# Hybrid encoder layer on eight cores: kernels kept on chip, more weight homes, 384 key columns, wider FFN2 pieces

## Chip, cores and metric

The kernel runs on 8 NeuronCores of one Trainium2 chip, each core with its own 64 of the 512 tokens and without exchange between them. The metric is the device time of the slowest core in microseconds (us).

## What is computed

One layer of a hybrid encoder, float32, D = 1024, 16 meta tokens ahead of 512 tokens (T = 528):

```python
h = h + 0.5 * swiglu(rmsnorm(h, ffn1_norm), w_gate1, w_up1, w_down1)      # d_ff = 2816
q, k, v, u, g_s, g_a = split(rmsnorm(h, mix_norm) @ w_in)                 # 1024, 256, 256, 512, 1024, 1024
y_attn = windowed_gqa(q, k, v, sink)      # 16 heads of 64, 4 kv heads; |t - s| <= 128, ALiBi, meta keys global
y_ssm = ssm_branch(u, ...)                # S5: 32 groups of 16 channels, 64 complex states, both directions; GELU, GLU
h = h + (sigmoid(g_s) * (y_ssm @ w_branch_ssm) + sigmoid(g_a) * (y_attn @ w_branch_attn)) @ w_out
h = h + 0.5 * swiglu(rmsnorm(h, ffn2_norm), w_gate2, w_up2, w_down2)
out = rmsnorm(h, final_norm)[:, 16:]
```

`windowed_gqa` puts the scores of keys outside the window at -1e30, so that they add nothing to the softmax.

## The kernel before

Each core gets the tokens rotated so that its own 64 come first. FFN1, u, keys and values are computed for all 528 positions on every core; queries, gates, attention, the branch products and FFN2 for the core's own 64.

**FFN1, u, K, V.** The weights come as pieces `c` of 128 x 2048 words (1.05 MB; FFN1's down pieces 1408 words). ScalarE rounds a piece to float32r (`split_hi`, line 1224), VectorE forms the rest (`split_lo`, line 1508), and TensorE multiplies in three terms with the weights standing (`stand`, line 751) or, for V, with the tokens standing (`value_tile`, line 965: five tiles of the 528 positions, the last of 16). Pieces 0 to 37 are FFN1 (two halves of 11 gate/up and 8 down pieces), 38 and 39 are u (`C_U`), 40 K, 41 V, 42 to 53 queries and gates (`own_chunk`, six products of two pieces each, called own0 to own5), 54 the GLU weights, 55 to 60 the branch weights, 61 to 64 `w_out`, 65 to 86 FFN2's gate and up (11 blocks of two pieces), 87 to 97 its down product. From piece 42 on the tokens stand and the weights stream (`stream`, line 763; line 1182 for down): a product of 64 tokens is accumulated in two half banks, evacuated (line 1237 or 1881) and turned by TensorE (`turn`, line 772).

**Homes of the pieces.** SP alone issues the weight loads, in the order of the pieces. `slots()` gives each piece a home: 4 in `ring` from the start, 2 in `added` (open after `all_kept`), 2 in `wh_slot` (after K and after V), `x_slot` (after V), 2 in `more` after the last SSM input product, 5 in `more` after the last SSM output product, `keys_slot` after the last value product of attention: 17. A load waits (line 448) until the piece last held there is used. Since SP issues in order, a load that waits holds all later ones. With piece 48 (own3.0, home of V) SP also loads the key distances (line 451).

**SSM kernels under FFN1.** For each block i of 8 groups (4 blocks, in the order 0 to 3) the stages `ssm_slots` spread over 8 pieces make, beside FFN1's matmuls, the input kernels `w1`, the output kernels `cp` (in `kern`), the phase tables (in `sums`) and the near-diagonal kernels `toep` (rows `lags`, `lag0`, `krow`, which lie over `w1`). GpSimd stores each in DRAM (lines 670 to 679). `all_kept` waits until all have landed.

**The mixer.** After `token_rstd(1)` and `chunk_done >= C_U`, GpSimd loads the tables back, in this order: w1 of block 0, phases 0; then it waits for u regrouped (`u_in`; u goes through DRAM, lines 1358 and 1365, on ScalarE's queue), then w1 1, phases 1, cp 0, toep 0, w1 2, cp 1, toep 1, w1 3, and so on, each once its buffer is free (lines 692 to 701). TensorE's order is written out: V, own0, own1, input product of block 0 (line 995), of block 1, own2, of block 2, own3, of block 3, output product 0 (lines 1012, 1014), own4, output 1, scores of the first two head pairs, output 2, output 3; then eight head pairs: scores two pairs ahead (line 1037: two matmuls of 264 columns in two banks), values of the pair before (lines 1061, 1063), `turn_probs` (lines 1048, 1049: four tiles of 128 keys and one of 16). VectorE adds bias and distance (line 1800), takes the maximum (1803), scales (1813), copies the turned tile of 16 keys (1836); ScalarE takes the exponential (1419) and evacuates the other four tiles (1462). Scans of the SSM are VectorE's (lines 1499 to 1503, 1769).

**FFN2.** Block j holds 256 columns of gate and 256 of up; each of its two pieces (4 row tiles each) is loaded by two DMAs of 512 KB whose runs in DRAM are 256 words (1 KB):

```python
rows = raw(c).rearrange("p (k q n) -> p k q n", k=4, q=2)
weight_chunk(c, [(rows[:, :, q, :], kview(w)[:, 4 * k:4 * k + 4, j * 256:(j + 1) * 256])
                 for q, w in enumerate((ffn2_w_gate[0], ffn2_w_up[0]))])
```

ScalarE takes SiLU of the turned gate half (1479), VectorE the product (1871). The down pieces have runs of 4 KB. `final norm` and the store end the kernel.

## Time and profile before

| | us |
|---|---|
| median of 3 runs (lowest, highest) | 722.23 (720.06, 732.86) |
| the profiled execution | 726.84 |
| its span, slowest core (core 5) | 724.5 |
| spans of the eight cores | 713.4 to 724.5 |

The span is from a core's first to its last instruction; the profiled execution's time is 2.3 us more. Page and rows are of core 5, if no other is named. TensorE (PE) is busy 92% of the span, VectorE (DVE) 52%, ScalarE (ACT) 26%, GpSimd (POOL) 18%; the core moves 129.98 MB, 179 GB/s over the span. A share of the DMA engines near 1 in a window means that all 16 had a packet under way all the time. In the timeline the ends of matmuls are modelled, so starts are the better marks. Cores 0 to 3 and 4 to 7 are the two dies; their medians are 717.3 and 720.8 us.

### The profile page before, as it was taken

The page shows a single profiled execution, that of the slowest core. Times are in us where ns is not written, and L with a number is a line of the kernel's source. Part 1 is how long each engine was busy: PE and PEld are TensorE (multiplying, and loading weights), DVE is VectorE, ACT ScalarE, POOL GpSimd, SP SyncE. Part 2 cuts the span into 40 slices and gives each one's busy share as a digit, 9 for nine tenths or more (in the row PEclk, how much of TensorE's full clock was granted, in tenths as well). Part 3 has the DMA queues.
Part 4 walks back from the last instruction along what each step waited for, and adds up shares of the span by engine and source line. Part 5 has one row for each costly group of instructions (what it writes and reads, how often), then busy time and mean ns, then how long its engine had stood idle before and what let it go on. Part 6 is the DMA issues. An engine that isn't in the chain of part 4 may idle for free.

```text
span 724.5 us, 11800 instructions; the slowest of 8 cores (713.4 to 724.5 us)
## 1 busy us (share of the span) xinstructions
PE 669.6 (92%) x5033; PEld 571.0 (79%) x5033; DVE 379.3 (52%) x586; ACT 185.3 (26%) x272; POOL 130.5 (18%) x283
## 2 busy tenths in 40 slices
PE   3799989999999999999999999999896989999866
PEld 3799989999999999999999999997562354444313
DVE  3654357867595478774786655430658181322101
ACT  3435213231212132323223233111332243200000
POOL 3688952000500041000200020201201000000000
PEclk9899999999999999999999999999979899999998
DMA  7634232315446354344234354967999899999993
GB/s 208 147 75 118 67 109 73 114 55 182 118 137 175 121 147 117 102 121 152 71 113 137 108 154 123 311 141 217 306 329 326 294 307 266 279 271 285 324 357 116
DMA packets 134499, 129.98 MB, mean 179 GB/s; under 512 B 16272, under 2 KB 113552, under 8 KB 132400
## 3 DMA queue, kind: packets, MB, share of 16 engines
q1 hardware_dynamic: 116800, 100.22, 47.9%
q0 software_dynamic: 6592, 26.76, 10.6%
q10 hardware_dynamic: 11056, 2.25, 1.9%
q8 instruction: 40, 0.66, 0.4%
q14 instruction: 11, 0.09, 0.0%
HBM read 115.01 MB, written 14.19 MB: 178 GB/s over the span
## 4 chain that ended last, share of the span: by engine, by line
PE 64%; issue 13%; POOL 8%; DMA 8%; DVE 4%; ACT 1%; SPq 0%; POOLq 0%; DVEq 0%
PE PS L751 49%; DMA wh_slot<-in_w_in 5%; PE PS L763 4%; POOL prm L526 3%; DMA toep<-toep_kept 2%; PE PS L965 2%; PE PS L837 2%; DMA x_nat<-in_tokens 1%; PE PS L772 1%; PE PS L1012 1%; PE PS L818 1%; POOL prm L535 1%; POOL prm L530 1%; PE PS L1014 1%; POOL prm L539 1%
## 5 line engine op out<-in xcount | busy, mean ns | idle before, releaser
L751 PE MATMUL PS<-xh,wh 128*128 128x264 f32 x800 | 166.3, 289 | 4.8 <-DVE ring_lo L1704 3.2
L751 PE MATMUL PS<-xl,wh 128*128 128x264 f32 x800 | 164.8, 288 | 0.0
L751 PE MATMUL PS<-xh,ring_lo 128*128 128x264 f32 x800 | 164.5, 287 | 0.0
L751 PEld LDWEIGHTS PS<-xh,wh 128*128 128x128 f32 x800 | 126.2, 191 | 5.8 <-issue 3.7
L751 PEld LDWEIGHTS PS<-xl,wh 128*128 128x128 f32 x800 | 126.0, 191 | 0.0
L751 PEld LDWEIGHTS PS<-xh,ring_lo 128*128 128x128 f32 x800 | 125.6, 191 | 0.0
L1508 DVE TENSOR_TENSOR ring_lo<-ring,wh 128x2048 fp32r<-128x2048 f32 (+1 forms) x41 | 83.6, 2038 | 28.6 <-ACT wh L1224 28.4
L1224 ACT ACTIVATE wh<-ring 128x2048 fp32r<-128x2048 f32 (+1 forms) x41 | 69.6, 1697 | 58.9 <-PE PS L751 47.1
L751 PE MATMUL PS<-gh,wh 128*128 128x264 f32 x352 | 71.8, 285 | 1.3 <-issue 1.3
L751 PE MATMUL PS<-gl,wh 128*128 128x264 f32 x352 | 71.8, 285 | 0.0
L751 PE MATMUL PS<-gh,ring_lo 128*128 128x264 f32 x352 | 71.6, 284 | 0.0
L751 PEld LDWEIGHTS PS<-gh,wh 128*128 128x128 f32 x352 | 54.4, 188 | 1.7 <-issue 1.7
L751 PEld LDWEIGHTS PS<-gh,ring_lo 128*128 128x128 f32 x352 | 54.6, 189 | 0.0
L751 PEld LDWEIGHTS PS<-gl,wh 128*128 128x128 f32 x352 | 54.5, 189 | 0.0
L1309 ACT ACTIVATE t<-t 128x528 f32<-128x528 f32 x22 | 14.2, 646 | 124.3 <-DVE t L1662 124.3
L1665 DVE TENSOR_TENSOR t<-PS,rstd_b 128x528 f32<-128x528 f32 x22 | 15.4, 702 | 45.5 <-PE PS L751 45.5
L772 PEld LDWEIGHTS PS<-fold,x_area 128*128 128x128 f32 x208 | 25.9, 196 | 16.9 <-issue 6.5
L679 POOL DMA_DIRECT2D toep_kept<-w x32 | 19.1, 604 | 75.6 <-ACT w L1281 48.6
L728 POOL TENSOR_TENSOR rstd_o<-var_o,expo 128x1 f32<-128x1 f32 x2 | 1.1, 561 | 162.9 <-DVE var_o L1857 162.9
L772 PE MATMUL PS<-fold,x_area 128*128 128x64 f32 x208 | 29.1, 286 | 1.1 <-ACT x_area L1237 1.0
L1681 DVE SCALAR_TENSOR_TENSOR hT<-PS,hT 128x528 f32<-128x528 f32 x16 | 11.3, 708 | 34.2 <-PE PS L751 33.6
L1881 DVE TENSOR_SCALAR x_area<-PS,rstd_o 128x512 f32<-128x512 f32 x11 | 8.3, 751 | 35.7 <-PE PS L763 34.8
(281 smaller groups left out, 882.5 us busy)
## 6 DMA issues: line engine op xcount, KB each, us to landing
ring<-in_ffn_w_gate SPq DMA_DIRECT2D x27, 512.0 KB, 12.9
ring<-in_ffn_w_up SPq DMA_DIRECT2D x27, 512.0 KB
ring<-in_ffn_w_down SPq DMA_DIRECT2D x16, 384.0 KB
ring<-in_w_in SPq DMA_DIRECT2D x6, 1024.0 KB
ring<-in_ffn_w_down SPq DMA_DIRECT2D x16, 320.0 KB
more<-in_ffn_w_gate SPq DMA_DIRECT2D x10, 512.0 KB, 9.7
more<-in_ffn_w_up SPq DMA_DIRECT2D x10, 512.0 KB, 9.9
w_kept<-w POOLq DMA_DIRECT2D x4, 1024.0 KB, 5.3
```

The costliest lines, as they stand in the source:

```text
L526: step(pool.tensor_tensor(o, x0, x1, op))
L679: pool.dma_start(toep_dram[i, s].rearrange("c g n -> g c n"), krow[:, c0:c0 + P]).then_inc(toep_kept, 16)
L751: ins = pe.matmul(PS[:, bank + a, 0:HALF], w[:, cols], xt[:, k, a * HALF:(a + 1) * HALF], start=k == 0 and n == 0, stop=k == nk - 1 and n ...
L763: ins = pe.matmul(PS[half_of(k), bank, :], x(k), raw(c)[:, k * 512:(k + 1) * 512], start=first and k < 2, stop=last and k >= nk - 2)
L772: ins = pe.matmul(PS[:, TR_BANK[b], o:o + OWN], ev[:, b % 2, j * P:(j + 1) * P], fold[:], start=True, stop=True)
L837: pe.matmul(PS[:, banks[0], g * 2 * CH:(g + 1) * 2 * CH], kern[:, ri, g].rearrange("p i c -> p (i c)"), bb_apart[:, ri, g].rearrange("p d ...
L965: ins = pe.matmul(PS[0:cols.stop - cols.start, bank, o:o + nv], xt[:, k, cols], w[:, k * nv:(k + 1) * nv], start=k == 0 and n == 0, stop=k ...
L1224: act.activation(hi(c)[:, 0:words(c)], raw(c)[:, 0:words(c)], ACT.Copy).then_inc(w_hi, 1)
L1309: act.activation(t1[:, b], t1[:, b], ACT.Silu).then_inc(silu_done, 1)
L1508: ve.tensor_tensor(left(c)[:, 0:words(c)], raw(c)[:, 0:words(c)], as_f32(hi(c)[:, 0:words(c)]), ALU.subtract).then_inc(w_lo, 1)
L1665: ve.tensor_tensor(in_halves(t2[:, b]), pair_of(4 * b + 2), in_halves(rstd_b[:]), ALU.mult).then_inc(up_scaled, 1)
L1681: ve.scalar_tensor_tensor(out=h, in0=pair_of(down_bank(half, m)), scalar=0.5, in1=h, op0=ALU.mult, op1=ALU.add).then_inc(down_added, 1)
```

## The change

1. The blocks' kernels are made in the order 1, 2, 3, 0. `w1` and `kern` are no longer overwritten in the mixer: block 0's stay in place and are the buffers of the even blocks (`w1b[0]`, `cpb[0]`), so that block 0 has no store and no load of w1 and cp. The rows `lags`, `lag0`, `krow` have a place of their own, and the waits on stores move with them.
2. A third home in `added` (over the tables `prm`, of which only R8 lives on). SP loads pieces 42 to 44 between u's two pieces, once `all_kept` holds. 18 homes.
3. GpSimd loads phases 0, w1 1, toep 0, phases 1, cp 1 and toep 1 before it waits for u.
4. Attention takes 384 columns rather than 528: the first 192 positions, the first 16 of each of the four next stretches of 64 (a core's meta keys can only stand there), the last 128. The scores of a head pair are three matmuls in one bank, four pairs ahead; probabilities are turned in three tiles, V is three tiles of 128. The middle tile's tokens are gathered by VectorE (`xk`), their rstd by two matmuls (`rk`). The key distances are six DMAs. VectorE's copy of the tile of 16 goes.
5. FFN2's pieces hold 512 columns of gate or of up (runs of 2 KB, one DMA each), ten blocks in turn, and one block of both halves as before. SiLU and product take 256 columns at a time.

```diff
-SLOTS, ADDED, MORE = 4, 2, 6
+SLOTS, ADDED, MORE = 4, 3, 6
+MADE = [*range(1, KS), 0]
-          **{n: C_U - 1 for n in range(S_ADDED, S_HI)}, **{n: C_Q + 7 for n in range(S_MORE, S_SCAN)},
+          **{n: C_U - 4 for n in range(S_ADDED, S_HI)}, **{n: C_Q + 7 for n in range(S_MORE, S_SCAN)},
...
+            w1b = [w1[:]]
+            cpb = [kern[:].rearrange("p q g s c -> p q g (s c)")]
+            w1b.append(sb("w1b", [P, 2, GB, P], stack=s2)[:])
+            cpb.append(sb("cpb", [P, 2, GB, P], stack=s2)[:])
...
+        def score_bank(t):
+            return (0, 6, 1, 7)[t % 4]
+        def key_pieces(row):
+            blocks = row[..., AHEAD:AHEAD + BLOCKS * OWN].rearrange("p (b n) -> p b n", n=OWN)[:, :, 0:META]
+            return row[..., 0:AHEAD], blocks, row[..., T - WINDOW:T]
...
         def all_kept(eng):
-            for s in (w1_kept, cp_kept, phase_kept):
-                eng.wait_ge(s, 16 * KS)
+            for s, n in ((w1_kept, KS - 1), (cp_kept, KS - 1), (phase_kept, KS)):
+                eng.wait_ge(s, 16 * n)
             eng.wait_ge(toep_kept, 16 * CHUNK * KS)
...
             for j in (0, 1):
                 c = C_U + j
                 weight_chunk(c, [cols_of(c, t * KD * P, P, win, 0, KD, COL_U + (2 * j + t) * P) for t in (0, 1)])
+                if j == 0:
+                    for c in range(C_Q, C_Q + ADDED):
+                        own_weights(c)
...
-            for j in range(UP2):
+            for j in range(UP2 - 1):
                 for k in (0, 1):
                     c = C_UP2 + 2 * j + k
-                    rows = raw(c).rearrange("p (k q n) -> p k q n", k=4, q=2)
-                    weight_chunk(c, [(rows[:, :, q, :], kview(w)[:, 4 * k:4 * k + 4, j * 256:(j + 1) * 256])
-                                     for q, w in enumerate((ffn2_w_gate[0], ffn2_w_up[0]))])
+                    weight_chunk(c, [cols_of(c, 0, 512, (ffn2_w_gate[0], ffn2_w_up[0])[j % 2], 4 * k, 4, j // 2 * 512)])
...
-                pool.wait_ge(w1_ev, 2 * i + 2)
-                pool.dma_start(w1_dram[i], w1_row).then_inc(w1_kept, 16)
-                pool.wait_ge(kernels_ready, i + 1)
-                pool.dma_start(cp_dram[i], kern_row).then_inc(cp_kept, 16)
+                if i < KS - 1:
+                    pool.wait_ge(w1_ev, 2 * i + 2)
+                    pool.dma_start(w1_dram[MADE[i]], w1_row).then_inc(w1_kept, 16)
+                    pool.wait_ge(kernels_ready, i + 1)
+                    pool.dma_start(cp_dram[MADE[i]], kern_row).then_inc(cp_kept, 16)
...
             all_kept(pool)
+            phases_in(0)
+            input_kernel_in(1)
+            output_kernels_in(0)
+            phases_in(1)
+            output_kernels_in(1)
             spread_decay(0)
             spread_decay(1)
-            input_kernel_in(0)
-            phases_in(0)
+            pool.wait_ge(chunk_done, C_V + 1)
             for s in u_in:
                 pool.wait_ge(s, 16 * CHUNK)
-            input_kernel_in(1)
-            phases_in(1)
-            output_kernels_in(0)
+            pool.tensor_copy(u_own, U[:, :, 0:OCH]).then_inc(u_own_ready, 1)
             input_kernel_in(2)
-            output_kernels_in(1)
             input_kernel_in(3)
...
-                for h in (0, 1):
-                    ins = pe.matmul(PS[:, score_banks(t) + h, 0:HALF], q, kT[part, a, h * HALF:(h + 1) * HALF],
-                                    start=True, stop=True)
+                for dst, keys in zip(of_keys(PS[:, score_bank(t), 0:KEYS]), key_pieces(kT[part, a])):
+                    ins = pe.matmul(dst, q, keys, start=True, stop=True)
...
+            scores(2)
+            scores(3)
             turn_y(0)
...
-                if t + 2 < TILES:
-                    scores(t + 2)
+                if t + 4 < TILES:
+                    scores(t + 4)
...
+            def turn_up(j):
+                if j % 2 == 0:
+                    after(pe, silu2, j // 2)
+                else:
+                    after(pe, gg2, j // 2)
+                turn(B_UP2 + j)
...
+            for dst, src in zip(xk, (xh, xl)):
+                ve.tensor_copy(dst[:, :, 0:OWN], src[:, :, P:AHEAD])
+                blocks = src[:, :, AHEAD:AHEAD + BLOCKS * OWN].rearrange("p k (b n) -> p k b n", n=OWN)[:, :, :, 0:META]
+                ve.tensor_copy(dst[:, :, OWN:P].rearrange("p k (b n) -> p k b n", n=META), blocks)
...
-                ve.wait_ge(t_mm, t + 1)
-                after(ve, pv_mm, t - 1)
-                ve.tensor_copy(ptr[:, t % 2], PS[0:REST, 5, 0:P]).then_inc(pt_dve, 1)
```

## Rows read from the trace of the kernel before

**Rows 1.** Windows, core 5: length, busy by engine, clock, DMA share, GB/s.

```profile
400.00:500.00 100.00, 97.40 (x802) 96.31 (x801) 43.84 (x57) 21.81 (x26) 9.39 (x17) 1.00 0.62 174
500.00:606.00 106.00, 89.88 (x636) 51.94 (x633) 57.14 (x136) 34.84 (x87) 9.17 (x19) 0.92 0.95 302
606.00:677.00 71.00, 69.96 (x370) 30.87 (x368) 15.02 (x30) 10.15 (x20) 0.57 (x1) 1.00 1.01 283
677.00:713.00 36.00, 25.44 (x113) 8.90 (x114) 1.92 (x5) 0.56 (x2) 0.00 (x0) 1.00 0.95 333
```

**Rows 2.** TensorE's timeline. Columns: start us, busy us, engine, line, operation, tiles.

```profile
574.05 1.15 PE L1037 MATMUL PS<-kT,x_area 64*128 64x264 f32 x4
...
605.46 1.10 PE L772 MATMUL PS<-fold,x_area 128*128 128x64 f32 x8
...
631.25 5.37 PE L763 MATMUL PS<-more,x_area 128*64 128x512 f32 x24
...
647.04 1.94 PE L763 MATMUL PS<-ring,x_area 128*64 128x512 f32 x8
...
651.66 1.94 PE L763 MATMUL PS<-ring,x_area 128*64 128x512 f32 x8
...
715.26 2.00 PE L772 MATMUL PS<-fold,x_area 128*128 128x64 f32 x16
```

**Rows 3.** The chain that ended last, at the value product: start us, us, what.

```profile
486.37 14.33 PE PS L965 x120
```

**Rows 4.** Groups of instructions from 574 to 606 us, VectorE.

```profile
L1800 DVE SCALAR_TENSOR_TENSOR x_area<-x_area,negslope,PS 128x528 f32<-128x528 f32 x6 | 4.6, 761 | 14.9 <-PE PS L1037 14.9
...
L1803 DVE TENSOR_REDUCE mx<-x_area 128x1 f32<-128x528 f32 x6 | 4.2, 703 | 0.9
...
L1813 DVE TENSOR_SCALAR x_area<-x_area,den 128x528 f32<-128x528 f32 x7 | 3.5, 495 | 0.2
...
L1836 DVE COPY x_area<-PS 16x128 f32<-16x128 f32 x8 | 2.2, 278 | 6.6 <-PE PS L1049 6.6
```

**Rows 5.** GpSimd's timeline: the issue of tables from DRAM.

```profile
499.65 0.53 POOL L692 DMA_DIRECT2D w1b<-w_kept  x1 [41.75 <-DMA U<-u_regroup]
...
512.90 0.53 POOL L692 DMA_DIRECT2D w1b<-w_kept  x1 [11.17 <-PE PS L995]
...
545.93 0.53 POOL L700 DMA_DIRECT2D cpb<-cp_kept  x1 [13.13 <-PE PS L1014]
```

**Rows 6.** Busy windows, core 5, ahead of the mixer (columns as in rows 1).

```profile
430.00:440.00 10.00, 10.00 (x84) 10.00 (x83) 4.34 (x5) 2.91 (x4) 0.00 (x0) 1.00 0.40 110
490.00:500.00 10.00, 10.00 (x88) 9.61 (x87) 0.00 (x0) 0.00 (x0) 0.35 (x1) 1.00 0.74 216
```

**Rows 7.** SP's queue, 415 to 465 us: weight loads of w_in.

```profile
422.82 24.49 SPq L448 DMA_DIRECT2D ring<-in_w_in  x7
```

**Rows 8.** Stores of toep: GpSimd's timeline, then their landing in the tile view.

```profile
421.10 4.76 POOL L679 DMA_DIRECT2D toep_kept<-w  x8 [14.45 <-DVE w L1585]
...
DMA to landing us min/median/max: 2.3/5.7/6.0
```

**Rows 9.** ScalarE's timeline: the split of u's second piece.

```profile
448.85 1.90 ACT L1224 ACTIVATE wh<-ring 128x2048 fp32r<-128x2048 f32 x1
```

**Rows 10.** Busy windows, core 5: 2 KB runs, then 1 KB runs.

```profile
570.00:588.00 18.00, 17.53 (x143) 9.62 (x143) 9.39 (x24) 7.17 (x22) 0.00 (x0) 1.00 1.00 327
640.00:670.00 30.00, 30.00 (x160) 13.35 (x156) 5.89 (x13) 1.67 (x6) 0.00 (x0) 1.00 1.00 283
```

**Rows 11.** Busy windows of all cores, 700 to 712 us: core 4, then core 5.

```profile
700.00:712.00 12.00, 8.09 (x50) 4.94 (x46) 3.36 (x9) 1.19 (x2) 0.56 (x1) 0.80 0.11 28
...
700.00:712.00 12.00, 8.81 (x38) 2.86 (x40) 0.00 (x0) 0.00 (x0) 0.00 (x0) 1.00 0.92 371
```

**Rows 12.** Waits of TensorE, 500 to 724 us: us in total, times, longest.

```profile
PE PS L1012 <- DMA toep<-toep_kept: 6.7, 1, 6.7
...
PE PS L995 <- DMA w1b<-w_kept: 2.7, 1, 2.7
```

More of the change, by code:

```diff
@@ L92 @@
 UP2 = FF // 256
+WIDE = UP2 // 2
 C_DOWN2 = C_UP2 + 2 * UP2
@@ L960, in value_tile @@
             def value_tile(t):
-                cols = tile(t)
                 bank, o = value_at(t)
+                back = slice(T - WINDOW, T)
+                of_hi, of_lo = ((xh[:, :, 0:P], xl[:, :, 0:P]), xk, (xh[:, :, back], xl[:, :, back]))[t]
                 for k in range(KD):
-                    for n, (xt, w) in enumerate(((xh, hi(C_V)), (xh, left(C_V)), (xl, hi(C_V)))):
-                        ins = pe.matmul(PS[0:cols.stop - cols.start, bank, o:o + nv], xt[:, k, cols],
+                    for n, (xt, w) in enumerate(((of_hi, hi(C_V)), (of_hi, left(C_V)), (of_lo, hi(C_V)))):
+                        ins = pe.matmul(PS[:, bank, o:o + nv], xt[:, k, :],
                                         w[:, k * nv:(k + 1) * nv], start=k == 0 and n == 0, stop=k == KD - 1 and n == 2)
@@ L995, in ssm_input @@
                         ins = pe.matmul(PS[:, bank + g // 4, (g % 4) * NCH:(g % 4 + 1) * NCH],
[L996 removed]
+                                        w1b[par][:, ri, g, :], U[:, i * GB + g, :], start=True, stop=True)
                     ins.then_inc(sin_mm, 1)
@@ L1042, in turn_probs @@
                 pe.wait_ge(p_ready, t + 1)
-                if t == 0:
-                    pe.wait_ge(y_ev, 2)
                 after(pe, pt_act, t)
-                after(pe, pt_dve, t)
-                for j in range(FULL):
-                    pe.transpose(PS[:, 2, tile(j)], sc[:, t % 3, tile(j)], ident[:])
-                pe.transpose(PS[0:REST, 5, 0:P], sc[:, t % 3, tile(FULL)], ident[:]).then_inc(t_mm, 1)
+                for j in range(KTILES):
+                    ins = pe.transpose(PS[:, 2, tile(j)], sc[:, t % 3, tile(j)], ident[:])
+                ins.then_inc(t_mm, 1)
             def values(t):
@@ L1053, in values @@
                 pe.wait_ge(pt_act, t + 1)
[L1054 removed]
                 dims = slice((2 * a + b) * DH, (2 * a + b + 1) * DH)
[L1056 removed]
+                for j in range(KTILES):
                     for r in (0, 1):
                         own = slice(r * OWN, (r + 1) * OWN)
[L1059 to L1063 removed]
+                        ins = pe.matmul(PS[own, 4, t * OWN:(t + 1) * OWN], vt[:, j, dims], pt[:, t % 2, j, own],
+                                        start=j == 0, stop=j == KTILES - 1)
                 ins.then_inc(pv_mm, 1)
@@ L1070, in _ @@
             pe.wait_ge(k_ready, 2)
-            for t in range(FULL):
-                value_tile(t)
-            value_tile(FULL).then_inc(chunk_done, 1)
+            pe.wait_ge(xk_ready, 1)
+            for n, row in enumerate((rk, rstd_b[0:1, T - WINDOW:T])):
+                ins = pe.matmul(PS[:, 5, 256 + n:257 + n], row, ones[0:1, 0:1], start=True, stop=True)
+            ins.then_inc(rk_mm, 1)
+            for t in range(KTILES):
+                ins = value_tile(t)
+            ins.then_inc(chunk_done, 1)
             pe.wait_ge(xo_ready, 1)
@@ L1177, in _ @@
                     if j and k == (1 if j == 1 else 0):
-                        after(pe, gg2, j - 2)
-                        turn(b - 1)
+                        turn_up(j - 1)
             def down_part(j, k, n):
@@ L1193, in _ @@
                 if j == 0:
-                    after(pe, gg2, UP2 - 2)
-                    turn(B_UP2 + UP2 - 1)
+                    turn_up(UP2 - 1)
             last = KF // 2 - 1
-            pe.wait_ge(gg2, UP2)
+            pe.wait_ge(gg2, WIDE + 1)
             pe.wait_ge(half_loaded, 32)
@@ L1423, in values_out @@
             def values_out():
+                act.wait_ge(rk_mm, 1)
                 act.wait_ge(chunk_done, C_V + 1)
-                for t in range(FULL + 1):
-                    n = tile(t).stop - tile(t).start
+                act.activation(rcol[:, FULL + 1:FULL + 3], PS[:, 5, 256:258], ACT.Copy).then_inc(rk_ready, 1)
+                act.wait_ge(rk_ready, 1)
+                for t in range(KTILES):
                     bank, o = value_at(t)
-                    ins = act.activation(vt[0:n, t, :], PS[0:n, bank, o:o + KVH * DH], ACT.Copy, scale=rcol[0:n, t:t + 1])
+                    ins = act.activation(vt[:, t, :], PS[:, bank, o:o + KVH * DH], ACT.Copy, scale=value_rstd(t))
                 ins.then_inc(v_ready, 1)
```

172 lines of the change are left out of this document (96 added, 76 removed).

## The prediction

> **What bounds the kernel now.** I read the busy windows of the slowest core first, then TensorE's timeline and waits, then the queues of SP and GpSimd. Up to 500 us TensorE is busy 97% and the DMA engines 62% of the time. From 500 to 713 us it is the other way round: DMA share 0.95, 1.01 and 0.95 in the mixer, in FFN2's gate and up and in its down product, at 302, 283 and 333 GB/s [rows 1]. TensorE runs through the gate and up blocks without a hole (4.62 us for one block of two pieces, from 647.04 to 651.66) and has caught up with the loads by the down product: that ends at 715.26, where its last product (two turns) begins [rows 2]. Behind it stand 9.2 us of final norm and store up to the span's 724.5. So two clocks set the end: when the last weight lands, and when TensorE, started on FFN2 at 631.25, is through. Both have to move.
>
> The bytes of the saturated stretch are 106 us x 302 + 71 x 283 + 36 x 333 GB/s = 32.0 + 20.1 + 12.0 = 64.1 MB [rows 1]. By the code: 50 weight pieces of 128 x 2048 x 4 B = 1.05 MB (52.4 MB), and from DRAM three w1 (1.05 each), three phase tables (0.59), four cp (1.05) and four toep (0.52), 11.2 MB. That agrees.
>
> **The loads' clock, part by part.**
> *Value product.* Now 120 matmul groups in 14.33 us [rows 3], 24 of them with only 16 tokens. Three tiles of 128 keys are 72 x 0.119 = 8.6 us: V ends 5.7 us sooner, at 495.0. Behind V wait three weight loads (SP) and the evacuations, so the saturated stretch also starts 5.7 us sooner. Hidden beside it: on VectorE four gathers of xh and xl and two of rstd, about 2.5 us by its 0.49 us for a 528-wide pass [rows 4], in gaps ahead of u's third tile; two tiny matmuls and one tiny copy. If that cover is gone, u's regrouping starts 2.5 us later.
>
> *Bytes taken out of the stretch.* Block 0's cp is never read back (1.05 MB). Block 1's w1, its phase table and its cp, and both toeps, now issued from 499.65 on [rows 5], go out right after the second norm, while u's first piece is under way: 1.05 + 0.59 + 1.05 + 2 x 0.52 = 3.74 MB. A third weight piece lies on chip before u: 1.05 MB. Together 5.84 MB. I put 0.5 MB back for what is still under way at 495, where at 500 nothing was. 5.3 MB at 302 GB/s = 17.7 us.
>
> *Is there room for them before 495?* The moved tables take the place of block 0's w1 and of two weight pieces issued behind V's; there are three of these now, and they go out after all_kept. From 430 to 440 us the DMA share is 0.40, from 490 to 500 it is 0.74 [rows 6]; so the 3.15 MB of the pieces, some 10 us at 302 GB/s, find an open bus. Queued behind them on SP stands u's second piece. u, K and V go out as pieces 34 to 37 are done, between 422.82 and 447.3 [rows 7]. The last toep stores are issued by 425.9 and lands at most 6.0 us later [rows 8], so all_kept holds near 431; 10 us for three pieces, 5 for u's second piece: 446. ScalarE wants it at 448.85 [rows 9]. 3 us of slack; each us beyond that is one on the path, since rstd stands behind that split on ScalarE and VectorE. I cost it at nothing, with 0 to 5 us as bounds.
>
> *Gate and up in 2 KB pieces.* 22 pieces, 23.1 MB. Now 1 KB runs, two DMAs each: 283 GB/s at full share. The stretch from 570 to 588 us, mostly w_out and branch weights in 2 KB runs, has 327 at share 1.00 [rows 10]; down's 4 KB runs 333. They differ in the other traffic, and the cores of a pair may share a limit: core 5 gets 371 GB/s from 700 to 712, when core 4 moves 28 [rows 11]. I take 314, between 283 (no effect) and 327: 81.5 us become 73.5, 8.0 us less. Since both cores would end together, I take back 1.3 us of the last product (11.5 MB at 320 rather than 333).
>
> The Trainium skill (DMA: Bandwidth & Descriptors, section Specifications) puts the smallest transfer for line rate at 512 B. By that rule 1 KB runs are already there and the pieces bring nothing, which is the first rival below. The row speaks against it: 283 GB/s at a share of 1.00 is not the 327 of the longer runs. By the rule the sum is 8 us worse.
>
> Sum: 5.7 + 17.7 + 8.0 - 1.3 = 30.1 us. The last landing moves from 712.7 to 682.6, the end of the down product from 715.3 to 685.2.
>
> **TensorE's clock.** 631.25 is reached through: V, 5.7 us less. Waits for tables: toep 6.7 us and w1b 2.7 us [rows 12]. Block 2's w1 was queued at 512.90 behind five tables; now GpSimd's queue is empty when it goes out (about 507), and toep of block 2, issued at 545.93 after the first SSM output, goes out some 10 to 14 us earlier [rows 5]. But a table still takes 10 to 17 us to land on a full bus, so a piece of the toep wait may stay: between 0 and 9.4 us gained, I take 8.5, nearer to the upper row, since the queue behind which it stood is gone. Attention, 574.05 to 605.46 [rows 2], goes at VectorE's pace. Per head pair: bias 761 ns, maximum 703, scaling 495, and a copy of 278 [rows 4]. 384 of 528 columns save 27% of the first three (0.53 us, if all goes by length; half of that if not), and the copy goes: 0.8 us, for six pairs behind the first 4.8. Scores are asked for four pairs ahead in one bank each, which saves little where VectorE sets the pace. I take 5 us (2 to 8). Together 5.7 + 8.5 + 5 = 19.2: FFN2 starts near 612.
>
> FFN2 itself keeps its matmuls: 11 blocks x 4.62 = 50.8, 11 down pieces x 1.8 = 19.8 (a block less its turn of about 1.0, halved), one turn more, and some 0.9 at the joints: 72.5 us. SiLU and the product are done for two blocks at once; turn j now waits for the SiLU or the product of the pair before, each under 1 us of work in a 9.2 us period: nothing. Without waits for loads the down product ends at 612 + 72.5 = 684.5.
>
> The homes suffice. 18 slots of 3.3 us are 59 us of loads ahead. The SP queue can stop at piece 64, which waits for the last SSM output, and at the two that wait for the GLU product and the last values; by the rate they are due within 5 us of that. I add 1 us for it. Other edits (the order 1, 2, 3, 0 of the blocks, block 0's w1 and cp no longer written out, 2.1 MB less, the lag rows in a place of their own, six small DMAs for the key distances rather than two) lie under FFN1's full TensorE or under V: nothing, 2 us at most if the short distance runs hold up own4.
>
> **Result.** The later of 685.2 and 684.5, plus 1: 686, 29 us before 715.3. The profiled execution took 726.84 (span 724.5, 2.3 around it): 697.8. The median of the three runs shown is 722.23, 4.6 below that execution; the same 29 us off it give 693.
>
> **Rivals.**
> *A: the pieces bring nothing.* Gate and up stay at 283 GB/s, the loads' clock is 8 us later: 701. For it: gate and up are in the stretch when all eight cores load at once, and the pair's sum is what saturates. Against: the longer runs' rates [rows 10].
> *B: what was moved ahead is paid there.* The 3.74 MB of tables at 302 GB/s are 12 us of bus in front of the regrouping of u, whose last part GpSimd saw at 499.65 [rows 5]. If it lands 12 us later, TensorE, which wants it about 13 us behind V's end, waits 4; if u's second piece is 5 us late as well, and the toep wait stays, FFN2 starts at 631.25 - 5.7 - 5 + 9 = 629.6, ends at 702: 709. With half of it 701.
> *C: slower.* The 2 KB runs of a matrix with rows of 11,264 B read worse than 1 KB runs from gate and up together. Without the 8 us the change gains 21; so it is slower than before once the 23.1 MB take 81.5 + 21 = 102.5 us, below 225 GB/s. At 200 GB/s, 115 us, the time is 735. Against it: w_in's 2 KB runs, rows of 18,432 B, never fell so low on a full bus.
> *D: more than forecast.* Gate and up at 327 GB/s (3 us less) and the mixer's remaining 26.7 MB half-way there, at 315 (4 us), with TensorE's upper bounds for tables and attention (4 us): 686 to 689.
>
> **Chances.** Forecast 0.52 (own range 688 to 698), D 0.09, A 0.19, B 0.17, C 0.03. The range takes in D's end and A and B's half: 685 to 708. Two per cent, 14.4 us, is about what a measurement of this kernel can tell from no change: the line is at 707.8. Faster: forecast, D, A and half of B: 0.88, less 0.02 for what I have not seen. Same 0.11, slower 0.03.
>
> **What the profile will show.** Right: V in about 8.6 us; DMA share near 1 from 495 on; less than 3 us of waits for toep and w1b; gate and up windows above 305 GB/s; FFN2 starting at 609 to 616; six pairs of attention at 2.2 us. Wrong: u's second split on ScalarE after 452 or a hole in TensorE before 461 (B); U landing after 508 (B); gate and up at 280 to 290 GB/s with TensorE waiting through them (A), or below 225 (C). If TensorE has no wait for a weight after 612, its clock alone sets the end, and the pieces' rate decides nothing.

## The result and the profile after

The changed kernel takes 703.95 us (median of 7 runs, 703.26 to 724.03), the kernel before 724.04 us beside it (7 runs): ratio 0.9738, 95% interval 0.971 to 0.9765: 20 us less by the medians, 19 by the ratio. The forecast was 693 us, 29 us less, in a range of 685 to 708; the range that it gave for its own mechanism alone was 688 to 698. Runs in which the cores of one die ran at a lower granted clock than the other's are left out of this ratio and of all means of runs below.

The profiled execution took 705.82 us, span 704.1 on core 7. I read the same views as before. First the busy windows (length, busy by engine, clock, DMA share, GB/s):

```profile
400.00:500.00 100.00, 97.06 (x777) 92.78 (x777) 43.15 (x62) 23.77 (x31) 10.98 (x20) 1.00 0.74 212
500.00:606.00 106.00, 89.53 (x578) 52.83 (x580) 53.07 (x129) 33.88 (x85) 5.70 (x12) 0.87 0.91 293
606.00:677.00 71.00, 70.27 (x372) 31.29 (x372) 15.62 (x27) 6.18 (x11) 0.57 (x1) 1.00 1.00 328
677.00:713.00 36.00, 21.15 (x115) 9.04 (x114) 3.65 (x10) 1.36 (x3) 0.55 (x1) 0.92 0.24 84
```

Against [rows 1]: the loads have moved ahead (0.74 for 0.62 in the first line), from 606 to 677 us they run at 328 GB/s where they had 283, and from 677 on the DMA engines are nearly done: the last weight lands near 685.5 (share 0.12 from 685.0 to 685.5, 0.02 behind it).

The 328 is not the rate of gate and up alone. SP issues the first piece of the down product at 635.7 to 643.5 us by core, at 656.3 to 673.1 before the change, so part of what lands up to 677 has down's runs of 4 KB. From 610 to 640 us what lands in either kernel is gate and up, since SP issues in order. Core 7 after, then core 5 before:

```profile
610.00:640.00 30.00, 29.27 (x162) 13.59 (x160) 8.31 (x15) 3.62 (x6) 0.57 (x1) 1.00 0.99 321
```

```profile
610.00:640.00 30.00, 29.27 (x161) 13.29 (x159) 7.30 (x14) 5.14 (x8) 0.57 (x1) 1.00 1.02 277
```

On the mean of the eight cores 318 GB/s for 284. TensorE's timeline (start, busy us) says that it does not use this:

```profile
502.82 3.79 PE L1043 MATMUL PS<-U,w 128*128 128x66 f32 x32
...
521.57 7.09 PE L1043 MATMUL PS<-U,w 128*128 128x66 f32 x32 [6.15 <-DMA w<-w_kept]
...
540.96 1.93 PE L1060 MATMUL PS<-kern,sx 128*32 128x512 f32 x6
...
557.64 3.23 PE L1060 MATMUL PS<-kern,sx 128*32 128x512 f32 x6 [2.46 <-DMA toep<-toep_kept]
...
567.41 3.46 PE L1060 MATMUL PS<-cpb,sx 128*32 128x512 f32 x6 [1.01 <-DMA toep<-toep_kept]
...
624.29 5.37 PE L810 MATMUL PS<-more,x_area 128*64 128x512 f32 x24
...
695.12 2.00 PE L819 MATMUL PS<-fold,x_area 128*128 128x64 f32 x16 [0.65 <-ACT x_area L1289]
```

FFN2 starts at 624.29 (631.25 before, 612 in the forecast) and its last product begins at 695.12 (715.26 before), 70.8 us later. The waits of TensorE from 490 to 713 us name no weight at all, but both tables, as [rows 12] did:

```profile
PE PS L1043 <- DMA w<-w_kept: 6.1, 1, 6.1
PE PS L1060 <- DMA toep<-toep_kept: 3.5, 2, 2.5
```

9.6 us of table waits, 9.4 before. They also cost clock: block 2's input product behind the hole takes 7.09 us where block 0's took 3.79, and the granted clock over 500 to 606 is 0.87, against 0.92 [rows 1]. That difference is one of the two cores: on the mean of the eight the clock of this window is 0.90 in both kernels, and the same product takes up to 7.1 us before the change too (core 0). GpSimd's timeline and the tile view of that table (its landing) show that the queue in front of it was empty, as I had said, and that it did not help:

```profile
506.90 0.54 POOL L739 DMA_DIRECT2D w<-w_kept  x1 [7.06 <-PE PS L1043]
...
544.91 0.53 POOL L748 DMA_DIRECT2D kern<-cp_kept  x1 [18.12 <-PE PS L1062]
```

```profile
DMA to landing us min/median/max: 14.6/14.6/14.6
```

1.05 MB in 14.6 us is 72 GB/s, in a stretch that moves 314 (507 to 521.5 us). Core 7 has the slowest landing, the eight have 9.6 to 14.6 us, 11.8 on the mean. The table shares the DMA engines with SP's pieces. The second row is the other half: output 2's tables go out at 544.91, not 10 to 14 us ahead of [rows 5], since they wait for output 0, which the program places behind input product 3, and that one behind the hole. SP's waits from 540 to 600 us, with the stop at piece 64:

```profile
SPq L482 <- PE PS L1062: 22.3, 1, 22.3
```

SP stands from 550 to 572.6. Until 560 the DMA share stays at 1.00, then the DMA engines are half idle:

```profile
561.00:572.00 11.00, 9.99 (x70) 4.88 (x66) 1.49 (x4) 0.38 (x1) 0.00 (x0) 0.84 0.50 167
```

Two steps came as forecast, read from the chain that ended last and from VectorE's groups in the attention:

```profile
461.41 11.80 DMA u_regroup<-scan_tmp
...
486.11 8.57 PE PS L1013 x72
```

```profile
L1863 DVE SCALAR_TENSOR_TENSOR x_area<-x_area,negslope,PS 128x384 f32<-128x384 f32 x5 | 3.1, 611 | 0.7 <-PE PS L1092 0.6
L1876 DVE TENSOR_SCALAR x_area<-x_area,den 128x384 f32<-128x384 f32 x7 | 2.9, 420 | 0.2
L1866 DVE TENSOR_REDUCE mx<-x_area 128x1 f32<-128x384 f32 x5 | 2.8, 553 | 0.7
```

V takes 8.57 us for 14.33 [rows 3]. The three passes over the scores take 1.58 us for 1.96, and the copy is gone [rows 4]. The attention lasts from 572.52 to 598.50, 26.0 us for 31.4 [rows 2]. The scores of two more head pairs, 1.8 us of TensorE, now stand ahead of its start.

One core at a time misleads here, since the cores differ by up to 10 us. For the experiments I took from each core's timeline and waits the same figures, and give means of the eight cores:

```
                     FFN2 starts  last product  waits for   weight   GB/s in   GB/s in
                                                w1 / toep   waits    610:640   640:670
before                  630.3        709.4      3.0 / 4.0    5.5       284       286
after                   619.6        690.5      3.4 / 3.1    0.0       318       326
1 KB runs               618.1        692.2      2.0 / 2.5    2.6       288       304
tables behind u         621.6        695.5      4.0 / 2.9    2.5
two homes               621.0        693.1      2.5 / 2.7    1.0
hold for w1             615.0        688.5      0.3 / 3.5    2.1
unchanged copy          621.4        692.6      2.7 / 3.1    0.3       314       315
early output            616.9        689.7      0.1 / 4.2    1.5       309       311
early output, hold      619.7        696.1      0.0 / 4.2    4.5
early output, 1 KB      617.2        696.9      0.0 / 4.4    7.2       279       294
unchanged copy, again   617.4        688.5      2.4 / 3.5    0.2       318       324
early tables            614.5        685.6      0.3 / 4.2    0.2       315       326
block 0 stored          622.3        693.3      1.5 / 2.7    0.1
half the bytes          615.6        686.4      0.0 / 3.8    0.0
```

The last column mixes gate and up with down's 4 KB runs; the one before it holds gate and up.

So the 19 us are 10.7 us up to FFN2's start and 8.2 us within FFN2. Up to FFN2's start, on the mean of the cores: V ends 5.0 us earlier, the stretch from there to the attention's start takes 72.4 us in both kernels (0.5 us less of table waits, 1.8 us of scores more), and the attention takes 5.7 us less. Within FFN2 5.3 us are weight waits (0.2 of the 5.5 in the table lie ahead of it); the other 2.9 were not traced to the end, but on cores 2 and 3 of the kernel before the granted clock was 0.81 from 677 to 709 us.

### The profile page after: what moved, and what is told of

It is laid out like the page before. It is cut to its first block, busy times and chain, and to the rows that moved or that the text cites. A ratio compares the mean times of both kernels' runs of the same rounds, so it can differ in the third digit from the quotient of the medians.

```text
span 704.1 us, 11544 instructions; the slowest of 8 cores (694.3 to 704.1 us)
## 1 busy us (share of the span) xinstructions
PE 659.7 (94%) x4925; PEld 565.0 (80%) x4925; DVE 374.7 (53%) x579; ACT 182.1 (26%) x266; POOL 128.2 (18%) x279
## 4 chain that ended last, share of the span: by engine, by line
PE 65%; issue 11%; DMA 9%; POOL 6%; DVE 4%; ACT 2%; ACTq 1%; POOLq 0%; DVEq 0%; SPq 0%
PE PS L798 46%; PE PS L810 7%; DMA mask<-in_ssm_mask 3%; DMA w<-w_kept 2%; PE PS L1043 2%; PE PS L884 2%; DMA toep<-toep_kept 2%; POOL prm L572 2%; DMA u_regroup<-scan_tmp 2%; PE PS L819 2%; PE PS L1013 1%; POOL prm L583 1%; PE PS L1060 1%; DMA x_nat<-in_tokens 1%; PE PS L865 1%
## 5 line engine op out<-in xcount | busy, mean ns | idle before, releaser
L726 POOL DMA_DIRECT2D toep_kept<-lag_row x32 | 19.0, 603 | 115.5 <-DVE lag_row L1641 66.9
```

The source lines that it names most:

```text
L726: pool.dma_start(toep_dram[MADE[i], s].rearrange("c g n -> g c n"), krow[:, c0:c0 + P]).then_inc(toep_kept, 16)
```

## The experiments

Twelve runs in three groups, each beside the kernel before: the first two groups on one chip, the third on another. Theory T: TensorE's clock alone sets the end, and the tables are what is left in it. Theory L: the loads' clock stands close behind and takes over as soon as TensorE is quicker.

### First group: parts undone, and the queue held

**1 KB runs (part 5 undone).**

```
-            for j in range(UP2 - 1):
+            for j in range(UP2):
                 for k in (0, 1):
                     c = C_UP2 + 2 * j + k
-                    weight_chunk(c, [cols_of(c, 0, 512, (ffn2_w_gate[0], ffn2_w_up[0])[j % 2], 4 * k, 4, j // 2 * 512)])
+                    rows = raw(c).rearrange("p (k q n) -> p k q n", k=4, q=2)
+                    weight_chunk(c, [(rows[:, :, q, :], kview(w)[:, 4 * k:4 * k + 4, j * 256:(j + 1) * 256])
+                                     for q, w in enumerate((ffn2_w_gate[0], ffn2_w_up[0]))])
```

> The changed kernel with FFN2's gate and up as before: 256 columns of each in a piece, two DMAs with runs of 1 KB, SiLU and product by single blocks. Theory T (TensorE's clock sets the end of the changed kernel: no wait for a weight after 624 us): the 23.1 MB take 81.5 us at 283 GB/s rather than about 70 at 328, the last landing goes from about 686 to 697 us and so passes TensorE's last need by 2 to 3 us: 3 to 6 us slower than the changed kernel, about 708, with waits for weights back in the down product. Theory L (the loads' clock still sets the end, as in half of the forecast): the whole 10 to 11 us are paid, 714 to 715. If the runs' length has no effect on the rate: 704, gate and up windows at the rate of the changed kernel.

Measured: 708.62 us, ratio 0.9661 (0.9586 to 0.9735) to the kernel before on this chip. Weight waits are back on six of eight cores, 2.6 us on the mean, and FFN2 takes 74.1 us, for 70.8 in the changed kernel and 71.2 in the copy on this chip. From 610 to 640 us the loads run at 288 GB/s, the copy's at 314, those of the kernel before at 284: so all else that was changed does not raise the rate, beyond what two chips differ.

**Tables behind u (part 3 undone).**

```
+            spread_decay(0)
+            spread_decay(1)
             phases_in(0)
-            input_kernel_in(1)
-            output_kernels_in(0)
-            phases_in(1)
-            output_kernels_in(1)
-            spread_decay(0)
-            spread_decay(1)
             pool.wait_ge(chunk_done, C_V + 1)
             for s in u_in:
                 pool.wait_ge(s, 16 * CHUNK)
+            input_kernel_in(1)
+            phases_in(1)
+            output_kernels_in(0)
+            output_kernels_in(1)
```

> The changed kernel with w1, phases and cp of block 1 and toep of blocks 0 and 1 loaded behind u's regrouping instead of ahead of it. Theory T: what the early loads bought is only that block 2's w1 doesn't queue behind them; they now come out of a busy bus, so w1 of block 1 lands near 510 and that of block 2 later than 521: TensorE's start of FFN2 2 to 6 us later, 706 to 710. ScalarE's wait for u's store (11.8 us in the changed kernel, 5.9 before) shortens and V starts 1.5 us earlier. Theory L (bytes count): 3.74 MB more in the saturated stretch, 12 us: 716. Theory N (the early loads brought nothing, as the same wait stands behind block 2's w1 either way): 703 to 705.

Measured: 710.13 us, ratio 0.9689 (0.9609 to 0.977). The last product begins at 695.5 on the mean, the latest of this group; both kinds of wait are there, w1 4.0 and weights 2.5 us. The run shows a price of part 3 as well: with no table ahead of them, the stores of u land after 3.0 to 5.9 us (median by core), where they take 7.5 to 9.5 in the changed kernel. V hardly profits: TensorE's wait ahead of it is 1.0 us for 1.2.

**Two homes ahead of u (part 2 undone).**

```
-SLOTS, ADDED, MORE = 4, 3, 6
+SLOTS, ADDED, MORE = 4, 2, 6
...
-                if j == 0:
-                    for c in range(C_Q, C_Q + ADDED):
-                        own_weights(c)
...
-            for c in range(C_Q + ADDED, C_GLU):
+            for c in range(C_Q, C_GLU):
```

> The changed kernel with two homes filled under FFN1 as before, issued behind V's piece; the third home unused (17 homes). Theory T: TensorE has no wait for a weight in FFN2 and the last landing is 9 us ahead of its use, so 1.05 MB (3.4 us of bus) less ahead changes nothing: 703 to 705; block 2's w1 shares the bus with one more piece and may land 0 to 2 us later. Theory L: 3.4 us slower, 707 to 708.

Measured: 707.89 and 708.71 us in two runs; weight waits of 1.0 us on the mean. Too little to size the part.

**SP held until block 2's input kernel has landed.**

```
+                if c == C_Q + 10:
+                    sp.wait_ge(w1_in[0], 16)
```

> The changed kernel; SP holds piece 52 and all later ones until block 2's w1 has landed. Theory T: w1 takes 14.6 us to land (506.9 to 521.5) because it shares the DMA engines with 5 to 6 MB that SP has queued; held back, it lands within 8 to 11 us, TensorE's wait of 6.1 us falls below 3, its granted clock does not fall to half beside it (block 2's input product 3.8 rather than 7.1 us), and FFN2 starts 5 to 8 us earlier: 696 to 699. What SP holds back is not missed, since it stops for 22 us later on anyway. Theory L: the held bytes are paid in full, 704 to 709. Rival Q (the load is slow by itself, not by sharing): landing still 13 us or more and 704.

Measured: 704.63 and 705.75 us, ratio 0.9619 (0.9492 to 0.9746). On core 7 the tile view of the same table and TensorE's waits from 490 us on read:

```profile
DMA to landing us min/median/max: 6.6/6.6/6.6
```

```profile
PE PS L1237 <- DMA more_in<-in_ffn_w_down: 1.6, 1, 1.6
PE PS L1237 <- DMA ring<-in_ffn_w_down: 1.4, 1, 1.4
```

With fewer pieces beside it the table lands in 6.6 us rather than 14.6 (5.4 to 7.8 on the eight cores for 9.6 to 14.6), and the wait for it is gone on all eight; the 0.3 us left in the mean are for block 3's table, on two cores. Block 2's input product takes 3.79 us on every core, where it took 7.1 on four of the changed kernel's. FFN2 starts at 615.0 on the mean. But 2.1 us of weight waits come up, so only part of it reaches the end. The wait for the table is thus a matter of who shares the DMA engines: shown. That the loads' clock is close behind: shown on this chip.

This group had no unchanged copy beside it. The next group, on the same chip and right after it, has one at 706.1 us, and the kernel before drifted between the two by 3.3 us (733.2 to 729.9, means). Against that copy, with 3 us to either side, the parts undone stand at +2.1 us (1 KB runs, mean 708.2), +4.3 us (tables, 710.4) and +2.2 us (homes, 708.3), and the hold at -0.9 us (705.2). So each part undone costs something by sign, as T and L both say, and none can be sized from here.

### Second group: the output product ahead of the hole

**The unchanged copy.** 

> The changed kernel again with one blank line fewer and nothing else, as the measure for the runs beside it on this chip. Expected: 702 to 708 us, spans of the eight cores 694 to 706 us with a mean near 699.5, FFN2 beginning near 619.6 us on the mean of the cores and its last turn near 690.5 us, PE waiting 9 us in all for block 2's input kernel and for the Toeplitz tables on the slowest core.

Measured: 704.62, 705.96 and 707.72 us (mean 706.1), mean span of the cores 701.1.

**Early output.** Output 0 fills the hole in front of input product 2.

```
             own_chunk(2, 1)
+            ssm_output(0)
             ssm_input(2)
             turn_own(2)
             own_chunk(3, 0)
             own_chunk(3, 1)
             ssm_input(3)
-            ssm_output(0)
             turn_own(3)
```

> Block 0's output product is put on TensorE ahead of block 2's input product, in the hole in which that product waits 1 to 6 us for its table; nothing else changes. Theory T (TensorE's clock alone sets the end and the hole is the cause): the hole is covered by about 10 us of output products, the tables of output 2 are asked for 20 us earlier, so both waits (9 us on core 7, 6.6 us on the mean) go but for 1 to 2 us; FFN2 begins 5 to 6 us earlier (614 on the mean) and the kernel is 4 to 6 us faster than the unchanged copy (698 to 701 us). Theory L (the loads' clock stands close behind): the start of FFN2 moves as much, but waits for a weight of 1 to 4 us come up in it and the kernel gains 1 to 3 us. Theory S (Sin rows are the rival: the output product waits for ScalarE's phases and VectorE's products instead): the hole stays, filled by another wait, and the time is the same within 1 us.

Measured: 705.43, 705.99 and 708.53 us (mean 706.65), mean span 699.5. The wait for w1 is gone (0.1 us on the mean) and FFN2 starts 4.5 us earlier than in the copy; the toep wait did not go (4.2 us), 1.5 us of weight waits came, and of the 4.5 us 2.9 reach the last product. The slowest core gains nothing. The toep wait is now at output 3 on all eight cores; output 2 waits for nothing. That is L, though its 1 to 3 us are seen only in the mean span (1.6 us). T's forecast fell short, and both theories had the toep wait wrong.

**Early output and the hold.**

```
+            ssm_output(0)
...
+                if c == C_Q + 10:
+                    sp.wait_ge(w1_in[0], 16)
```

> The kernel with the early output product, and SP in addition holding its eleventh own piece until block 2's input kernel has landed. Theory T: the table lands 6 to 8 us after its issue rather than 10 to 15, no wait for it is left, FFN2 begins at 611 to 614 us on the mean, 698 to 701 us in all. Theory L: the hold costs the queue 5 to 8 us of loading, weight waits of 2 to 5 us appear in FFN2 and the kernel is no faster than with the early output alone, or 1 to 2 us slower than it.

Measured: 708.3, 710.76 and 714.93 us (mean 711.3). Weight waits of 4.5 us on the mean against 1.5 (4.4 without cores 4 and 5, whose granted clock was 0.94 in the profiled run, the one of 714.93): once the hole is covered the hold buys nothing and costs the queue its loading, as L said.

**Early output, 1 KB runs.** The early output with the pieces of the first experiment.

```
+            ssm_output(0)
...
+                    weight_chunk(c, [(rows[:, :, q, :], kview(w)[:, 4 * k:4 * k + 4, j * 256:(j + 1) * 256])
+                                     for q, w in enumerate((ffn2_w_gate[0], ffn2_w_up[0]))])
```

> The kernel with the early output product, but FFN2's gate and up in pieces with 1 KB runs as before the change. If the loads' clock is close behind TensorE's with 1 KB runs (both theories say so), the earlier FFN2 start is eaten in whole by waits for weights: weight waits of 5 to 10 us in FFN2 on the mean of the cores, rate of the loads near 285 to 300 GB/s in FFN2, time 703 to 707 us, that is 4 to 7 us slower than the kernel with the early output alone. If instead the runs' length does not set the loads' rate, it is within 2 us of that kernel.

Measured: 708.37 to 712.52 us in four runs (mean 710.2), mean span 705.1 against 699.5. Busy windows from 610 to 640 us of core 6, this kernel first, then the early output with 2 KB runs:

```profile
610.00:640.00 30.00, 29.27 (x160) 13.20 (x158) 8.13 (x16) 3.71 (x8) 0.57 (x1) 1.00 0.98 279
```

```profile
610.00:640.00 30.00, 29.27 (x156) 12.85 (x156) 8.04 (x14) 3.03 (x5) 0.57 (x1) 1.00 0.98 306
```

At the same DMA share 279 GB/s against 306 (279 and 309 in the mean of the cores), weight waits of 7.2 us against 1.5. So part 5 is worth 3.5 us of time and 5.6 us of mean span in this kernel, and the way in which the pieces are cut does set the rate. The edit changes the length of the runs and, with it, the number of DMAs for a piece (two or one). At a share of 0.98 in both the DMA engines do not stand idle for an issue, which speaks for the runs; a kernel that changes only one of the two was not run. The Trainium skill (DMA: Bandwidth & Descriptors, section Specifications), by which 512 B are enough for line rate, would have had both at one rate: here 1 KB runs stay some 10% below 2 KB runs, and the measurement decides.

### Third group: the tables, part 1, and no loads' clock

**The unchanged copy.** 

> The changed kernel again (one blank line fewer), as the measure for the three runs beside it. Expected as in its first run: 702 to 708 us, FFN2 beginning at 619 to 622 us on the mean of the cores, its last turn at 690 to 693 us, table waits of 5 to 7 us and next to no wait for a weight.

Measured: 701.55, 703.49 and 705.2 us (mean 703.4), mean span 698.5.

**Early tables.** With the early output, and on GpSimd:

```
             spread_decay(2)
+            output_kernels_in(2)
             phases_in(3)
             spread_decay(3)
-            output_kernels_in(2)
             output_kernels_in(3)
```

> The kernel with the early output product, and on GpSimd the two loads of output 2's tables moved ahead of block 3's phases, which wait for a row of VectorE. With the early output alone these loads were issued at 528.3 us on core 7 and output 2 waited 4.0 us for the Toeplitz table; here they are issued near 518. Theory T: the wait of 4 us goes, FFN2 begins near 613 us on the mean and the kernel gains 3 to 4 us on the early output alone (mean span 695, 701 us in all). Theory L (the loads' clock now sets the end: the queue had a DMA share of 0.99 from 500 to 680 us and waits of 1.5 us for weights in the kernel with the early output): FFN2 begins as early, the weight waits grow by 2 to 4 us, the last turn stays at 688 to 690 us and the time within 1 us of the early output alone, which is 2 to 3 us below the unchanged copy.

Measured: 699.92 to 700.48 us in four runs (mean 700.2), ratio 0.9669 (0.9651 to 0.9687) to the kernel before where the copy has 0.9713 (0.9679 to 0.9747): 3.2 us below the copy, and every run below all of the copy's. This version beats both kernels. The toep wait stayed at 4.2 us. GpSimd's timeline, then TensorE's, core 7:

```profile
517.60 0.53 POOL L749 DMA_DIRECT2D toep<-toep_kept  x1
...
539.96 0.53 POOL L748 DMA_DIRECT2D cpb<-cp_kept  x1 [16.00 <-PE PS L1062]
540.48 0.53 POOL L749 DMA_DIRECT2D toep<-toep_kept  x1
```

```profile
536.01 1.93 PE L1060 MATMUL PS<-cpb,sx 128*32 128x512 f32 x6
...
541.32 1.93 PE L1060 MATMUL PS<-kern,sx 128*32 128x512 f32 x6
...
553.16 3.60 PE L1060 MATMUL PS<-cpb,sx 128*32 128x512 f32 x6 [4.37 <-DMA toep<-toep_kept]
```

I had looked at the wrong table. Output 2, at 541.32, waits for nothing, and it did not wait in the early output either. It is output 3 that waits: its tables go into the memory of output 1, so they can't go out before output 1 is through at 539.96, and at 540.48 plus 12.3 us they land at 552.8. By the same measure as before, output 1 would have to move ahead as well; that was not tried. The weight waits are 0.2 us here, so L's takeover did not happen on this chip; its copy loads at 324 GB/s from 640 to 670 us where that of the other chip had 315, but that this is the reason is not shown. T's 695 for the mean span (694.8) came out and its start of FFN2 near 613 nearly (614.5), but not by the moved tables, since the wait that they were to end was not there. The early output was not run alone on this chip, so that the 3.2 us are its work is argued, not shown.

**Block 0 stored and read back (part 1 undone).**

```
-            for s, n in ((w1_kept, KS - 1), (cp_kept, KS - 1), (phase_kept, KS)):
+            for s, n in ((w1_kept, KS), (cp_kept, KS), (phase_kept, KS)):
...
-                if i < KS - 1:
-                    pool.wait_ge(w1_ev, 2 * i + 2)
-                    pool.dma_start(w1_dram[MADE[i]], w1_row).then_inc(w1_kept, 16)
...
+                pool.wait_ge(w1_ev, 2 * i + 2)
+                pool.dma_start(w1_dram[MADE[i]], w1_row).then_inc(w1_kept, 16)
...
             phases_in(0)
+            input_kernel_in(0)
             input_kernel_in(1)
...
-                after(pe, w1_in[par], 16 * ((i + 1) // 2))
+                pe.wait_ge(w1_in[par], 16 * (i // 2 + 1))
```

(cp likewise.)

> Part 1 of the change undone: block 0's input and output kernels are stored with the others and read back into the same memory (4 MB more through the DMA engines, about 13 us of them at 320 GB/s, half of it ahead of u's chunks and half behind them). Theory B (the traffic is paid somewhere): u's regrouping and the value tiles are late by 1 to 3 us more than in the copy, block 0's input product waits for its table, SP's queue is 6 us behind, weight waits of 2 to 4 us come up in FFN2, and the kernel is 3 to 7 us slower than the copy. Theory T (the loads' clock has 9 us to spare on the mean and the stores lie where the DMA engines idle): within 2 us of the copy.

Measured: 709.67 to 711.42 us in four runs (mean 710.4), ratio 0.9813 (0.9789 to 0.9838): 7.0 us slower than the copy, 4.8 in the mean span. TensorE's wait in front of the value tiles, from 440 to 503 us of core 0, this kernel and then the copy:

```profile
PE PS L1113 <- DVE kT L1819: 6.5, 1, 6.5
```

```profile
PE PS L1112 <- DVE kT L1818: 1.2, 1, 1.2
```

On the mean of the cores 4.9 us for 1.3. What makes it is in ScalarE's timeline of core 0, again this kernel and then the copy:

```profile
479.19 4.52 ACTq L1411 DMA_DIRECT2D u_regroup<-scan_tmp  x2
483.81 1.91 ACT L1276 ACTIVATE wh<-ring 128x2048 fp32r<-128x2048 f32 x1 [19.72 <-issue]
```

```profile
478.03 1.08 ACTq L1410 DMA_DIRECT2D u_regroup<-scan_tmp  x2
479.21 1.92 ACT L1275 ACTIVATE wh<-ring 128x2048 fp32r<-128x2048 f32 x1 [14.39 <-issue]
```

The issue of two stores of u holds ScalarE for 4.52 us rather than 1.08, and the split of V's weights stands behind it in program order, 4.6 us late. The stores of u land later too: median 9.6 to 14.1 us by core, 7.6 to 8.9 in the copy, 5.9 to 7.8 before the change. Block 0's input product, which needs u, begins at 508.9 for 502.8. So the price is what theory B named, traffic in front of u, but paid there alone: no weight wait comes up in FFN2 (0.1 us), which B had wrong.

**Half the bytes.** The early tables, with half of the rows of 15 gate and up pieces not loaded: half of 15 pieces of 1.05 MB, and FFN2's values are others; every instruction of TensorE stays.

```
-  weight_chunk(c, [cols_of(c, 0, 512, (ffn2_w_gate[0], ffn2_w_up[0])[j % 2], 4 * k, 4, j // 2 * 512)])
+  weight_chunk(c, [cols_of(c, 0, 512, (ffn2_w_gate[0], ffn2_w_up[0])[j % 2], 4 * k, 4 if BEFORE[c] is None else 2, j // 2 * 512)])
```

> The kernel with early output and early tables, in which 15 of FFN2's 22 gate and up pieces (69 to 71 and 73 to 84) load only half of their rows, into homes that hold older weights: 7.5 MB, 23 us of the loads' clock, left out, and the values of FFN2 are other ones; every instruction of TensorE stays. This takes the loads' clock away. Theory T and L agree on what is seen if my account of two clocks holds: no wait for a weight, FFN2 in 70.8 us from its start to its last turn, so a last turn near 684 us and 695 us in all with a start near 613. The difference to the kernel with the full bytes is what the loads' clock costs there: under 1 us by T, 3 to 4 us by L.

Measured: 699.74, 704.13 and 704.52 us, mean span 695.6 against 694.8 with all bytes. Windows of core 7, this kernel and then the early tables:

```profile
600.00:690.00 90.00, 88.52 (x468) 39.03 (x464) 17.60 (x33) 7.37 (x14) 0.57 (x1) 1.00 0.65 209
```

```profile
600.00:690.00 90.00, 84.47 (x448) 36.91 (x444) 18.16 (x35) 6.35 (x12) 1.12 (x2) 0.99 0.86 277
```

The DMA engines idle a third of the time, FFN2 takes 70.8 us on the mean, and nothing is gained (the slowest core takes 2.6 us more than in the early tables). On this chip, then, TensorE's clock alone sets the end, in the early-tables version too, and the gain left lies in the mixer.

## Why the prediction was right and where it failed

The sign and the two clocks were right; the size was not, 29 us forecast for 20. 703.95 us lies in the stated range, but outside the 688 to 698 of the forecast's own mechanism: it lies in the part that was put there for rivals A and half of B, and neither is what happened. Step by step:

- *Value product, 5.7 us.* Right: 14.33 to 8.57 us, over at 494.7 for the 495.0 forecast. On the mean of the cores the end moved by 5.0 us.
- *The loads' clock.* It ended near 685.5 where 682.6, and 1 for SP's stop, was forecast. Gate and up had 318 GB/s on the mean of the cores (321 on core 7) for my 314. SP stood at piece 64 for 22.3 us where I had 5, and a share of 0.50 over 11 us is 5.5 us of idle DMA engines where I had added 1.
- *Room ahead of u.* u's second split is at 447.38 on ScalarE, in time. The store in front of u's regrouping took 11.80 us on core 7, and TensorE waited 1.5 us ahead of V (1.2 on the mean) for 0.9 before. Rival B was there in small. Block 0 stored shows that only part 1 kept it small: with block 0's tables stored, and 2.1 MB more read back in front of u, it is 7.0 us.
- *Waits for tables, 8.5 of 9.4 us gained.* **This step failed.** 9.6 us are left (6.5 on the mean of the cores, 7.0 before). I took the upper end "since the queue behind which it stood is gone", and the wait was not for that queue but for a share of the DMA engines: 14.6 us to landing beside SP's pieces, 6.6 us with SP held (means of the cores 11.8 and 6.7). And the 10 to 14 us that output 2's tables were to gain hung on output 0, whose place in TensorE's order the change leaves behind the hole. The text itself said that a table takes 10 to 17 us on a full bus and then did not count it.
- *Attention, 5 us.* Right in size: 5.4, 5.7 on the mean. The three passes gave 0.38 us of the 0.53, and the scores of two more pairs, 1.8 us, lie ahead of the start; with them charged to it the part gives 3.9 us (an estimate from these rows), still between the 2 and 8 that were stated.
- *FFN2, 72.5 us from its start to the last product.* Right: 70.8.
- *FFN2's start at 612.* It was 624.3 on core 7. That sets the latest of eight cores against a forecast made on core 5, and so takes in a lower clock (0.87 for 0.92) that the means do not have. On the mean the start was due at 630.3 less 19.2, 611.1, and came at 619.6, 8.5 us late; the failed step gave 0.5 us where it was to give 8.5, which is 8.0 of it.
- *Which clock sets the end.* The forecast had them equal at 685. With TensorE 10 us late it decided alone, and, as the last sentence of the prediction had it, the pieces' rate then decides nothing beyond the end of the weight waits. That makes 20 of 29 us.
- *Gate and up in 2 KB pieces.* Right: 318 for 284 GB/s from 610 to 640 us, where 314 for 283 was forecast. It is the pieces' doing: side by side 309 for 279, and the kernel with 1 KB runs and all else changed has 288 (the copy on that chip 314), against 284 before. Rival A, by which the pieces bring nothing, is refuted; C, slower reads of 2 KB runs, as well.

On the failed step: the table had 72 GB/s beside SP's queue, of 314 in all. An even half would be 157 GB/s, 6.7 us for 1.05 MB (an estimate from these rows), which is about what it took with SP held. The Trainium skill (DMA: Bandwidth & Descriptors, section Queues, rings and completion order) says that each DMA engine takes turns between the queues that have work for it, a packet of each. The run agrees that an empty queue of one's own is no right of way; equal shares it does not show.

## What to carry to other kernels

A wait for a DMA on a full bus does not end when its queue is empty: ask what else the DMA engines serve from the issue to the landing, and take the landing time from a row of the same stretch. Follow each early load back to the instruction that frees its memory; if that stands in another engine's written order behind the hole, move it there first, and do so for every buffer of the pair, not only for the one that waits now. When two clocks end within a few us of each other, work out the gain of each alone: the time moves by the smaller one, and a part that speeds the other clock shows as slack only. And read the rate of one kind of load from a window in which only that kind lands: when all loads move ahead, the same window on the clock holds other ones.

## What was not expected of the hardware

Two chips gave the same kernel 706.1 and 703.4 us (the first result, 704.0 as the mean of five runs, lies between), with loads at 315, 324 and 326 GB/s from 640 to 670 us (314, 318 and 318 from 610 to 640). Weight waits followed an earlier FFN2 on the first (1.5 us) and not on the second (0.2 us); that the rate is the reason is not shown. A few us can only be told between kernels of one group. And an issue is not free on a full bus: two stores of 264 KB held ScalarE for 4.52 us where they took 1.08 with less traffic in front, and the weights behind them paid for it.
